# A decoder layer on eight cores: attention heads with two sets of K, Q and V, and the next head's projection mixed into the current head's attention

**Trace summary.** How to read it: one execution, slowest core, us unless ns; L and a number is a source line. 1 busy time by engine, 2 the same in 40 slices (tenths; PEclk the granted TensorE clock), 3 DMA queues, 4 the chain that set the end, 5 groups by cost and what they waited for, 6 DMA issues and landing times.

```text
span 7825.8 us, 100735 instructions; the slowest of 8 cores (7777.1 to 7825.8 us)
## 1 busy us (share of the span) xinstructions
PE 4783.4 (61%) x31296; PEld 2663.5 (34%) x31296; DVE 4171.4 (53%) x7281; ACT 4099.8 (52%) x11290; POOL 754.1 (10%) x452
## 2 busy tenths in 40 slices
PE   3415666666655582224777777777777777777774
PEld 1114444444322231112333333333333333333331
DVE  0032222222222223556777777777777777777774
ACT  0043222233333313115777777777777777777771
POOL 0000000000000000001111111111111111111110
PEclk7656666666677775666788888888888888888887
DMA  9930002000211131101111211111222111122226
GB/s 143 139 102 1 1 1 33 1 1 1 33 17 17 22 68 22 22 1 33 33 33 33 39 33 33 33 33 33 34 36 35 33 33 33 33 36 36 33 38 118
DMA packets 179921, 285.48 MB, mean 36 GB/s; under 512 B 27937, under 2 KB 139041, under 8 KB 176321
## 3 DMA queue, kind: packets, MB, share of 16 engines
q0 software_dynamic: 168960, 243.85, 20.5%
q1 hardware_dynamic: 10434, 35.20, 1.3%
HBM read 514.46 MB, written 8.39 MB: 67 GB/s over the span
## 4 chain that ended last, share of the span: by engine, by line
PE 39%; ACT 22%; issue 18%; DVE 15%; DMA 5%; DVEq 1%; ACTq 0%; another core or an unknown queue 0%; POOL 0%; POOLq 0%; SPq 0%
ACT arena L1131 11%; PE psar L1085 7%; PE psar L1110 6%; PE psar L564 5%; DMA arena<-w_ada 4%; DVE arena L1115 4%; PE psar L1152 4%; PE psar L849 3%; PE psar L661 3%; PE psar L637 2%; ACT L1131 2%; PE psar L925 2%; PE psar L1070 1%; ACT L1095 1%; PE psar L808 1%
## 5 line engine op out<-in xcount | busy, mean ns | idle before, releaser
L1131 ACT ACTIVATE arena<-arena 128x128 bf16<-128x128 bf16 x8192 | 2470.5, 389 | 538.4 <-PE psar L1152 536.8
L1110 PE MATMUL psar<-arena 128*128 128x512 bf16 x4096 | 1294.1, 428 | 1055.6 <-DVE arena L1115 912.2
L1134 DVE SCALAR_TENSOR_TENSOR arena<-arena 128x1024 bf16<-128x1024 bf16 x1024 | 1645.8, 1607 | 521.3 <-ACT arena L1131 521.2
L1115 DVE TENSOR_TENSOR arena<-arena,psar 128x512 f32<-128x512 f32 x2048 | 1402.0, 685 | 450.2 <-PE psar L1110 300.8
L1085 PE MATMUL psar<-arena 128*128 128x512 bf16 x4096 | 1108.7, 420 | 120.6 <-ACT arena L1073 120.6
L1110 PEld LDWEIGHTS psar<-arena 128*128 128x128 bf16 x4096 | 365.4, 105 | 1645.9 <-issue 1464.2
L1152 PEld LDWEIGHTS psar<-arena 128*128 128x128 bf16 x8192 | 648.9, 111 | 353.8 <-issue 184.5
L1152 PE MATMUL psar<-arena 128*128 128x128 bf16 x8192 | 739.2, 243 | 29.4 <-DVE arena L1134 29.4
L1085 PEld LDWEIGHTS psar<-arena 128*128 128x128 bf16 x4096 | 411.3, 106 | 588.1 <-issue 304.1
L1058 POOL TENSOR_TENSOR arena<-arena 128x2048 bf16<-128x2048 bf16 x128 | 544.9, 4257 | 11.6 <-DMA arena<-peer_v 9.6
L1073 ACT COPY arena<-psar 128x1024 bf16<-128x1024 bf16 x256 | 256.6, 1002 | 318.7 <-PE psar L1070 318.4
(11 more groups left out here) (191 smaller groups left out, 4354.7 us busy)
## 6 DMA issues: line engine op xcount, KB each, us to landing
arena<-peer_u POOLq DMA_DIRECT2D x128, 512.0 KB, 5.2
arena<-peer_v POOLq DMA_DIRECT2D x128, 512.0 KB, 5.3
arena<-w_ada POOLq DMA_DIRECT2D x24, 2048.0 KB, 38.3
arena<-xw SPq DMA_DIRECT2D x16, 1024.0 KB, 6.0
arena<-w_adaf POOLq DMA_DIRECT2D x8, 2048.0 KB, 16.2
arena<-w_in POOLq DMA_DIRECT2D x6, 2048.0 KB, 34.0
arena<-w_in POOLq DMA_DIRECT2D x8, 1024.0 KB, 13.3
arena<-w_out POOLq DMA_DIRECT2D x4, 2048.0 KB, 16.0
```

The lines of the kernel that those rows point to most:

```text
L1110: ins = e.matmul(py.t, lhsT=w_.t[:, tt * 128:(tt + 1) * 128], rhs=v_.t[:, cb_ * 512:(cb_ + 1) * 512], start=(i == 0), stop=(i == 1))
L1115: P.op('dve', lambda e: e.tensor_tensor(out=dst, in0=dst, in1=py.t, op=ALU.add), reads=[x1, py], writes=[x1])
L1131: ins = e.activation(out=eg_.t[:, h, :], in_=sB.t[:, tt, h, :], func=AF.Exp, bias=b_.t[:, tt, h:h + 1])
L1134: P.op('dve', lambda e: e.scalar_tensor_tensor(out=eg_.t, in0=eg_.t, scalar=1.0, in1=eg_.t, op0=ALU.is_ge, op1=ALU.mult), reads=[eg_], wri ...
```

**Old kernel.**

- time before, median of 2 runs: 7796.91 us (7795.08 to 7798.74)
- the profiled execution: 7827.54 us; span of its slowest core 7825.8 us
- spans of the eight cores: 7777.1 to 7825.8 us
- TensorE busy: 4783.4 us (61%)
- VectorE busy: 4171.4 us (53%)
- ScalarE busy: 4099.8 us (52%)
- matmuls of the projections, L564: x5120, 385.7 us
- matmuls of the scores, L637, and of the product with V, L661: x1600 each, 248.7 and 249.9 us

**Reference program.**

```python
h = modulate(rms_norm(x, g_mix[l]), sh_m, sc_m)
p = jnp.einsum('bsd,dp->bsp', h, w_in[l])
da_q, da_k, da_v, ml_q, ... = jnp.split(p, PROJ_SPLITS, axis=-1)
qa = rope(da_q.reshape(B, S, 2 * DA_HEADS, DA_QK), pos)
ka = rope(da_k.reshape(B, S, 2 * DA_HEADS, DA_QK), pos)
va = da_v.reshape(B, S, DA_HEADS, DA_V)
# differential_attention, for each block of 128 queries:
s = jnp.einsum('bqhd,bkhd->bhqk', q_blk, k).astype(jnp.float32) * scale
s = jnp.where(kpos[None, :] <= qpos[:, None], s, -jnp.inf)
p = jax.nn.softmax(s, axis=-1).reshape(B, DA_HEADS, 2, Q_BLOCK, S)
a = p[:, :, 0] - lam * p[:, :, 1]
o = jnp.einsum('bhqk,bkhe->bqhe', a.astype(v.dtype), v)
oa = (rms_norm(oa, da_norm[l]) * (1.0 - lam_init)).reshape(B, S, DA_WIDTH)
```

**Change tried.** A second set of kT, qT and V is carved out of free SBUF, and heads take the two sets in turn. The projection of a head becomes a list of 17 items (16 tiles and the last tile's rotary work), and its attention a list of 56 items. Head 0 is projected alone; then, for each head, its attention items are emitted with the next head's projection items spread evenly among them. The weight loads of a group of four heads are emitted with the first item of that group's first head.

```diff
+    kTs = [kT, P.carve("kT2", B + 15424, [128, 2048], BF16)]
+    qTs = [qT, P.carve("qT2", B + 19520, [128, 1024], BF16)]
+    Vs = [V, P.carve("V2", B + 21568, [128, 16, 144], BF16)]
...
+    def proj_items(hd):
+        grp, hl = hd // 4, hd % 4
+        c0 = hl * 128
+        kT_, qT_, V_ = kTs[hd % 2], qTs[hd % 2], Vs[hd % 2]
+        st = {'pend': None}
+        items = []
+
+        def post(pp, tt):
+            rope_T(pp, 0, tt, kT_, tt * 128)
+            P.op('act', lambda e: e.activation(out=V_.t[:, tt, 0:128], in_=pp.t[:, 128:256], func=AF.Identity,
+                                               scale=valid.t[:, tt:tt + 1]), reads=[pp, valid], writes=[V_])
+            if tt >= 8:
+                rope_T(pp, 256, tt, qT_, (tt - 8) * 128)
+
+        def mk(tt):
+            def it():
+                if tt == 0 and hl == 0:
+                    wts[grp] = (load_w(w_in, OFF_DAQ + grp * 512, 512), load_w(w_in, OFF_DAK + grp * 512, 512),
+                                load_w(w_in, OFF_DAV + grp * 512, 512))
+                wq, wk, wv = wts[grp]
                 pp = nxt(ps_p, 'p')
                 proj_tok(wk, c0, 128, tt, pp, 0)
                 proj_tok(wv, c0, 128, tt, pp, 128)
                 if tt >= 8:
                     proj_tok(wq, c0, 128, tt, pp, 256)
...
+                if st['pend'] is not None:
+                    post(*st['pend'])
+                st['pend'] = (pp, tt)
+            return it
+        for tt in range(16):
+            items.append(mk(tt))
+        items.append(lambda: post(*st['pend']))
+        return items
...
+    for it in proj_items(0):
+        it()
+    for hd in range(8):
+        A = attn_items(hd)
+        Bq = proj_items(hd + 1) if hd + 1 < 8 else []
+        na, nb = len(A), len(Bq)
+        j = 0
+        for i, a in enumerate(A):
+            a()
+            while j < nb and (j + 1) * na <= (i + 1) * nb:
+                Bq[j]()
+                j += 1
+        while j < nb:
+            Bq[j]()
+            j += 1
```

More of the change, by code:

```diff
@@ L590, in rms_scale @@
         P.op('act', lambda e: e.activation(out=sso.t[:, out_col:out_col + 1], in_=sso.t[:, 2:3], func=AF.Exp, scale=-0.5), reads=[sso], writes=[sso])
[L592 to L607, removed]
+    kTs = [kT, P.carve("kT2", B + 15424, [128, 2048], BF16)]
+    qTs = [qT, P.carve("qT2", B + 19520, [128, 1024], BF16)]
+    Vs = [V, P.carve("V2", B + 21568, [128, 16, 144], BF16)]
+    for V_ in Vs:
+        P.op('dve', lambda e, V_=V_: e.tensor_copy(out=V_.t[:, :, 128:129], in_=valid.t.unsqueeze(2)), reads=[valid], writes=[V_])
+    wts = {}
+    def proj_items(hd):
[16 more added lines that the diff above has]
+                wq, wk, wv = wts[grp]
                 pp = nxt(ps_p, 'p')
@@ L612, in phase_mixers @@
                     proj_tok(wq, c0, 128, tt, pp, 256)
[L613 to L625, removed]
@@ L626, in phase_mixers @@
-            gbuf = {}
-            def emit_S(i):
-                qi, m, ks, nk = groups[i]
[L630 to L644, removed]
+                if st['pend'] is not None:
[6 more added lines that the diff above has]
+        return items
+    def attn_items(hd):
+        kT_, qT_, V_ = kTs[hd % 2], qTs[hd % 2], Vs[hd % 2]
+        groups = []
+        for qi in range(8):
+            nk = 9 + qi
+            for m in range(2):
+                for g0 in range(0, nk, 4):
+                    groups.append((qi, m, list(range(g0, min(g0 + 4, nk))), nk))
+        gbuf = {}
+        st = {'po': None}
+        def emit_S(i):
+            qi, m, ks, nk = groups[i]
+            psb = nxt(ps_s, 's')
+            ptb = nxt(pt, 'pt')
+            gbuf[i] = (psb, ptb)
+            def mm(e):
+                ins = None
+                for j, kj in enumerate(ks):
+                    ins = e.matmul(psb.t[:, j, :], lhsT=kT_.t[m * 64:(m + 1) * 64, kj * 128:(kj + 1) * 128],
+                                   rhs=qT_.t[m * 64:(m + 1) * 64, qi * 128:(qi + 1) * 128], start=True, stop=True)
+                return ins
+            P.op('pe', mm, reads=[kT_, qT_], writes=[psb])
+        def mk(i):
+            def it():
+                qi, m, ks, nk = groups[i]
+                if i == 0:
+                    emit_S(0)
@@ L645, in phase_mixers @@
                 if m == 0 and ks[0] == 0:
-                    po = nxt(ps_o, 'o')
+                    st['po'] = nxt(ps_o, 'o')
+                po = st['po']
                 if i + 1 < len(groups):
@@ L650, in phase_mixers @@
                 n = len(ks)
-                P.op('act', lambda e, psb=psb, ptb=ptb, n=n: e.activation(out=ptb.t[:, 0:n, :], in_=psb.t[:, 0:n, :],
-                                                                          func=AF.Exp, scale=0.125), reads=[psb], writes=[ptb])
+                P.op('act', lambda e: e.activation(out=ptb.t[:, 0:n, :], in_=psb.t[:, 0:n, :], func=AF.Exp, scale=0.125),
+                     reads=[psb], writes=[ptb])
                 if (8 + qi) in ks:
                     j = ks.index(8 + qi)
-                    P.op('dve', lambda e, ptb=ptb, j=j: e.tensor_tensor(out=ptb.t[:, j, :], in0=ptb.t[:, j, :], in1=tribf.t,
-                                                                        op=ALU.mult), reads=[ptb, tribf], writes=[ptb])
@@ L658, in av @@
-                def av(e, ks=ks, ptb=ptb, m=m, po=po, nk=nk):
+                    P.op('dve', lambda e: e.tensor_tensor(out=ptb.t[:, j, :], in0=ptb.t[:, j, :], in1=tribf.t, op=ALU.mult),
+                         reads=[ptb, tribf], writes=[ptb])
+                def av(e):
                     ins = None
                     for j, kj in enumerate(ks):
-                        ins = e.matmul(po.t[:, m, :], lhsT=ptb.t[:, j, :], rhs=V.t[:, kj, 0:129],
+                        ins = e.matmul(po.t[:, m, :], lhsT=ptb.t[:, j, :], rhs=V_.t[:, kj, 0:129],
@@ L662, in av @@
                                        start=(kj == 0), stop=(kj == nk - 1))
                     return ins
-                P.op('pe', av, reads=[ptb, V], writes=[po])
+                P.op('pe', av, reads=[ptb, V_], writes=[po])
                 if not (m == 1 and ks[-1] == nk - 1):
-                    continue
-                P.op('dve', lambda e, po=po: e.reciprocal(out=rz.t[:, 0:2], in_=po.t[:, :, 128]), reads=[po], writes=[rz])
+                    return
+                P.op('dve', lambda e: e.reciprocal(out=rz.t[:, 0:2], in_=po.t[:, :, 128]), reads=[po], writes=[rz])
@@ L668, in phase_mixers @@
                 P.op('dve', lambda e: e.tensor_tensor(out=rz.t[:, 1:2], in0=rz.t[:, 1:2], in1=lam.t[:, 0:1], op=ALU.mult),
                      reads=[rz, lam], writes=[rz])
-                P.op('act', lambda e, po=po: e.activation(out=t2.t, in_=po.t[:, 1, 0:128], func=AF.Identity, scale=rz.t[:, 1:2]),
+                P.op('act', lambda e: e.activation(out=t2.t, in_=po.t[:, 1, 0:128], func=AF.Identity, scale=rz.t[:, 1:2]),
                      reads=[po, rz], writes=[t2])
-                P.op('dve', lambda e, po=po: e.scalar_tensor_tensor(out=oa.t, in0=po.t[:, 0, 0:128], scalar=rz.t[:, 0:1], in1=t2.t,
-                                                                    op0=ALU.mult, op1=ALU.subtract), reads=[po, rz, t2], writes=[oa])
+                P.op('dve', lambda e: e.scalar_tensor_tensor(out=oa.t, in0=po.t[:, 0, 0:128], scalar=rz.t[:, 0:1], in1=t2.t,
+                                                             op0=ALU.mult, op1=ALU.subtract), reads=[po, rz, t2], writes=[oa])
@@ L674, in phase_mixers @@
                 rms_scale(oa.t, oa, 128, 3)
                 on = nxt(oan, 'n')
-                P.op('dve', lambda e, on=on: e.scalar_tensor_tensor(out=on.t, in0=oa.t, scalar=sso.t[:, 3:4], in1=dan.t,
-                                                                    op0=ALU.mult, op1=ALU.mult), reads=[oa, sso, dan], writes=[on])
+                P.op('dve', lambda e: e.scalar_tensor_tensor(out=on.t, in0=oa.t, scalar=sso.t[:, 3:4], in1=dan.t,
+                                                             op0=ALU.mult, op1=ALU.mult), reads=[oa, sso, dan], writes=[on])
@@ L678, in phase_mixers @@
                 tr = nxt(ps_tr, 't')
-                P.op('pe', lambda e, tr=tr, on=on: e.transpose(tr.t[:, 0, :], on.t, ident.t), reads=[on, ident], writes=[tr])
-                P.op('act', lambda e, tr=tr, hd=hd, qi=qi: e.copy(out=mixT.t[:, hd, qi * 128:(qi + 1) * 128], in_=tr.t[:, 0, :]),
+                P.op('pe', lambda e: e.transpose(tr.t[:, 0, :], on.t, ident.t), reads=[on, ident], writes=[tr])
+                P.op('act', lambda e: e.copy(out=mixT.t[:, hd, qi * 128:(qi + 1) * 128], in_=tr.t[:, 0, :]),
@@ L681, in phase_mixers @@
                      reads=[tr], writes=[mixT])
+            return it
+        return [mk(i) for i in range(len(groups))]
+    for it in proj_items(0):
[13 more added lines that the diff above has]
+            j += 1
```

**Predicted.** TensorE's instruction stream, its clock and its waits, was taken to set the pace of the attention heads. 7797 + 20 (waits) + 25 (weights) + 30 (clock) gave about 7870 us; predicted 7865 us, range 7750 to 7960.

**Outcome.** The kernel now needs 1.0% more time.

The changed kernel took 7885.21 us (median of 11 runs, 7874.39 to 7931.38) against 7812.29 us of the kernel before (median of 10 runs): a ratio of 1.0104, with a 95% interval of 1.0081 to 1.0127. It is slower by about 1%, inside the range of the prediction and on the side that it named.

What follows compares the result with a forecast made beforehand.

Steps and rivals of the forecast that it cites:

- the two long waits: TensorE's transposes behind the normalisation chain (31.5 us in 180) and the second rotary chain (22.5 us) stay unfilled inside their items.
- a small wait would be traded for a new one: Attention heads: projection's ScalarE wait goes, 6.6 us a head; exp queues behind projection copies, about +9 us a head.
- The relief: In the projection, TensorE's wait for ScalarE goes, 6.6 us a head.
- The net of the two: New exp wait less the removed projection wait: +3 us a head, +20 us over the seven overlapped heads.
- the second group's weights would come late: At head 4's projection, loads take 34.0 us to land, with buffers free perhaps 15 us ahead: +25 us, once.
- the clock would nearly cancel: In mixed heads, projection matmuls lose at the lower clock and attention gains where it stays up: +4 us a head, +30 us.
- The strongest way to the other side: Projection bursts keep the clock high through attention: 21 us a head less over seven heads, ending near 7700 us; no separate chance.

**Why the prediction was right.**

The main cause of the loss is a new wait. The product with V waits 137.2 us for its exp and mask on core 5, against 46.3 us before, because the exp of the next score group stands in ScalarE's queue behind the copies of the projection item that was mixed in. With the mixing kept and only the exp and the mask emitted ahead of the item, these waits fell to 38.4 us, the attention stage became 107.3 us shorter, and the whole kernel went from a ratio of 1.0104 to one of 0.9925. The same move without the mixing made the stage only 29.5 us shorter. So 77.8 us hang on the order of the queues and the mixing together, more than the 65.5 us that the stage lost.

The account of core 5 in the attention stage, from the rows of the two traces:

| term | before | after | difference |
|---|---|---|---|
| product with V, waits | 46.3 us | 137.2 us | +90.9 us |
| projection, waits for ScalarE (the V copy) | 53.1 us | 6.8 us | -46.3 us |
| projection, waits for weights | 0 | 23.1 us | +23.1 us |
| rotary transposes, waits | 182.2 us | 170.1 us | -12.1 us |
| transpose behind the normalisation, waits | 223.1 us | 224.3 us | +1.2 us |
| projection's matmuls, busy | 378.4 us | 461.3 us | +82.9 us |
| scores and product with V, busy | 498.6 us | 438.2 us | -60.4 us |
| sum | | | +79.3 us |
| length of the stage | 1375.7 us | 1441.2 us | +65.5 us |

The waits are those of TensorE. The sum is 13.8 us over the measured length, as much as some of the terms. Neighbouring groups of matmuls overlap in the trace, so their busy times need not add up; how much of the rest that is was not separated, and no term is better known than to that.

- **That the two long waits would not be filled: right.** Each item is emitted whole, and the transpose behind the normalisation waits inside one. It waits 224.3 us against 223.1 us, the rotary transposes 170.1 against 182.2 us, 12.1 us less where the forecast had nothing. Together they were 405.3 us before and 394.4 us after, by far the larger part of TensorE's waits in the stage, and what a mixing would be expected to hide.
- **That a small wait would be traded for a new one: right in kind, too small in size.** About 9 us a head were forecast for the new one, the exp in the queue behind a projection item's ScalarE copies; it is 90.9 us over seven heads, 13 us a head, or 0.76 us for each of the 17 items. The forecast's own terms, one copy of 266 ns and one exp of 553 ns less 0.57 us of score matmuls, give 0.25 us, and not the 0.3 to 0.8 us that it took from them; that its upper end comes near the measured value is luck. It left out the V copy that stands between them (0.37 us in the timeline) and the mask on VectorE, which comes after the late exp: of the 90.9 us, 53.7 are waits put down to the exp and 44.2 to the mask, less 7.0 us of other small ones. The relief, a projection's wait for ScalarE, was forecast at 6.6 us a head and measured at the same, 46.3 over seven. The net of the two was +20 us in the forecast and is +44.6 us.
- **That the second group's weights would come late: right.** They were to be asked for only shortly before head 4's projection needs them. 25 us were forecast, and 23.1 us were measured on core 5, 26.5 us on the slowest core. With head 4's projection left behind head 3's attention, the wait is gone and the stage is 31.9 us shorter: the weights, and about a seventh of the rest.
- **That the clock would nearly cancel: right, a little too dear, and by numbers that the rows don't give.** Before, the clock was 0.84 of full speed in a projection stretch and 0.50 in an attention stretch; mixed, it was 0.66 to 0.73 in every window of 80 us from 780 to 1900 us of the slowest core but one, which was at 0.56 and holds the wait for the weights. The projection's matmuls lose 82.9 us, and the attention's gain 60.4 us: +22.5 us, where +30 us were forecast. The forecast said that at 0.50 throughout the projection would lose 10 to 15 us a head. Its 32 matmuls took 3.62 us at 0.50, 113 ns each, against a mean of 74 ns before, which makes an estimate of 25 us a head for 640. The measured loss is 11.8 us a head because the clock did not stay at 0.50. So that the term came out close is in part luck.
- **That the clock would not turn the change into a gain: right.** The strongest way to the other side was a clock that stays up through attention, worth 21 us a head. The attention's matmuls gained 8.6 us a head. The same 32 projection matmuls that took 1.95 us at a granted clock of 1.00, in head 0's projection, took 3.62 us at 0.50, the lower of the two levels, when they stood between score groups. From start to start (48 matmuls less 32, and 32 less 16) that is about 56 and 109 ns. The Trainium skill, "TensorE: Matmul & The Clock Gate", section "Wait — 56ns, not 53.3ns?", gives 106.7 ns cold and 55.6 ns warm from start to start for 128 columns. The trace agrees within 3%.
- **The second set of K, Q and V costs and brings nothing that shows by itself.** With it, and the projection in one block as before, the ratio was 0.9999 (0.9965 to 1.0033).

The sum of the forecast was +75 us on 7797; the medians differ by 73 us. That they agree so closely is luck: the new wait less the old one is 24.6 us above its forecast, while the rotary transposes are 12.1 us, the clock 7.5 us and the weights 1.9 us below theirs, and the account itself is 13.8 us off the stage. The mechanisms and their signs were right; the sizes cancelled.

The Trainium skill, "Perfetto Trace Analysis", section "Optimization Strategy", says that interleaving stretches with different bottlenecks may help. Here it did so only once the order within the queues was right: with the exp ahead, the mixed stage took 1333.9 us and the unmixed one 1346.2 us on core 5, 12.3 us for the mixing; with the exp behind, the mixing cost 65.5 us. The same page of the Trainium skill, section "Tensor Engine Instruction (MATMUL, LD_WEIGHTS)", calls ScalarE and VectorE strict first-in, first-out queues. The timeline agrees for ScalarE: it was idle for 4.34 us behind a copy that waits for a transpose, with the next exp's scores ready.

What stays open: whether the exp or the mask is the larger part, since both were moved together. And with the exp ahead the mixed kernel still pays for the weights (18.9 us) and for the clock (898.4 us of busy time in the projection, the scores and the product with V, against 876.8 us unmixed); what it would bring without them was not measured.

**What to carry to other kernels.**

When one stream of work is mixed into another, look at every engine's queue, and not only at the one that is to be filled. An operation whose input is ready (here the exp) must stand ahead of the foreign item's operations that wait for the busy engine; else the foreign item's wait becomes its own. A wait that sits inside an item, with its producer and its consumer emitted together, is not filled by placing other items around it. And a load that used to have a whole stage to land in is waited for when its consumer is moved forward and it is not. Here it waited for the buffers that the last projection of the group before held: on the slowest core it was issued at 1205.5 us, TensorE came to need it at 1225.0 us, and the loads took 36.5 us to land. An earlier load would want free buffers, which no run here tried.

**What the runs showed of the hardware that was not expected.**

- The granted clock in the mixed stage alternates between the two levels: 4 us windows beside each other show 0.50, 0.50 and 0.86. In one place (slowest core, windows of 2 us) it stood at 0.50 while TensorE ran the projection's 32 matmuls without a gap, up to 712 us, was 0.97 and 0.89 over the next 4 us, in which TensorE was busy for 0.93 us only, and was back at 0.50 from 716 us. So the burst was over when the upper level came, and most of that level fell into waits.
- From 600 to 1900 us of core 5 the granted clock rose from 0.66 to 0.69, and the busy time of the projection's, the scores' and the product's matmuls did not fall: it was 877.0 us before and 899.5 us after.
- Attention's matmuls gained from the mixture: the scores went from 248.7 to 216.0 us. But the time of a short group is not halved where the clock doubles. Four products with V take 0.59 to 0.62 us at the lower level and 0.39 to 0.40 us at the upper. Two more matmuls add 0.19 us at 0.50 (0.40 us for two, 0.59 for four) and 0.10 us at 1.00 (0.29 and 0.39), so it is the pace that doubles; what is left of the group's time hardly changes, and such a group gains a third.
